# A ring of gathered expert rows, divided into 6 buffers of u rows and 10 of v rows

**Profiler page.** One profiled execution on the slowest core, in us unless ns is written; L12 is line 12 of the kernel. 1 busy time (PEld: TensorE's weight loads), 2 busy tenths in 40 slices (PEclk: granted clock), 3 DMA queues, 4 the chain that ended last, 5 costly groups with the idle time before them and its releaser, 6 DMA issues.

```text
span 3470.1 us, 35903 instructions
## 1 busy us (share of the span) xinstructions
PE 2497.6 (72%) x12243; PEld 1770.6 (51%) x12243; DVE 2254.4 (65%) x5362; ACT 2040.8 (59%) x3425; POOL 1200.9 (35%) x1054
## 2 busy tenths in 40 slices
PE   8878477778867677788776776788766876555565
PEld 2224245555554565555654664555655655554553
DVE  0132355666686886666877876766977877776774
ACT  0101156666595785666766865655966766665664
POOL 0000022343333443343443433433333334443442
PEclk9998688899979788899788888898888888776778
DMA  8746599999999999999999999999999999999997
GB/s 317 259 154 203 194 365 345 400 416 414 416 389 419 408 406 419 413 415 416 398 419 416 394 410 417 408 414 418 402 418 419 368 393 421 421 417 417 413 419 311
DMA packets 249207, 1326.03 MB, mean 382 GB/s; under 512 B 28352, under 2 KB 28848, under 8 KB 115648
## 3 DMA queue, kind: packets, MB, share of 16 engines
q0 software_dynamic: 149072, 1083.68, 76.3%
q1 hardware_dynamic: 99952, 240.05, 18.7%
HBM read 1309.55 MB, written 14.09 MB: 381 GB/s over the span
## 4 chain that ended last, share of the span: by engine, by line
DMA 36%; PE 21%; ACT 16%; DVE 14%; issue 4%; POOL 3%; POOLq 0%; DVEq 0%; PEldq 0%; ACTq 0%
DMA pr_ring<-uv,pr_expert 30%; PE pairA L1346 9%; ACT pr_ring L1111 8%; DVE pr_ring L1636 7%; PE pairS L1152 4%; PE pairS L1135 4%; POOL pr_ring L933 3%; DMA sb_w<-w_out 2%; ACT pr_act_h L1107 2%; DMA sb_w<-w_pq 2%; ACT L1104 2%; DMA sb_w<-w_in 1%; PE bank L1135 1%; ACT L1057 1%; PE bank L1287 1%
## 5 line engine op out<-in xcount | busy, mean ns | idle before, releaser
L933 POOL DMA_INDIRECT pr_ring<-uv,pr_expert x1024 | 1177.0, 1149 | 1982.0 <-PE pairA L1346 1701.5
L1346 PE MATMUL pairA<-sb_ident,pr_ring 128*128 128x128 f32 x8192 | 1291.0, 325 | 785.9 <-ACT pr_ring L1111 771.2
L1636 DVE CUSTOM_DVE_ANT_0 pr_ring<-pr_ring,pr_h 128x1024 f32<-128x1024 f32 x1024 | 1240.5, 1224 | 664.9 <-DMA pr_ring<-uv,pr_expert 652.1
L1346 PEld LDWEIGHTS pairA<-sb_ident,pr_ring 128*128 128x128 f32 x8192 | 1164.2, 170 | 984.5 <-ACT pr_ring L1111 913.5
L1111 ACT ACTIVATE pr_ring<-pr_ring,pr_act_h 128x1024 f32<-128x1024 f32 x1024 | 1120.1, 1141 | 16.7
L1104 ACT ACTIVATE pr_act_h<-pr_dot 128x2 f32<-128x2 f32 x512 | 104.0, 203 | 924.5 <-DVE pr_dot L1636 923.2
L1135 PE MATMUL pairS<-sb_w,pr_hT 128*128 128x512 f32 x560 | 277.4, 629 | 27.5 <-DMA sb_w<-w_in 20.4
L1107 ACT ACTIVATE pr_act_h<-pr_act_h,pr_gate_h 128x1 f32<-128x1 f32 x1024 | 245.9, 287 | 16.8
L1135 PEld LDWEIGHTS pairS<-sb_w,pr_hT 128*128 128x128 f32 x560 | 106.3, 204 | 133.9 <-issue 108.0
L1104 ACT ACT_TABLE_LOAD x130 | 166.8, 1283 | 11.7 <-DVE pr_dot L1636 9.5
L1135 PE MATMUL bank<-sb_w,pr_sp 128*128 128x512 f32 x336 | 157.9, 592 | 0.0
(11 more groups left out here) (308 smaller groups left out, 2120.5 us busy)
## 6 DMA issues: line engine op xcount, KB each, us to landing
sb_w<-w_in SPq DMA_DIRECT2D x140, 512.0 KB, 11.5
sb_w<-w_out SPq DMA_DIRECT2D x64, 512.0 KB, 10.1
sb_w<-w_pq SPq DMA_DIRECT2D x64, 512.0 KB, 11.9
ad_w<-w_ada SPq DMA_DIRECT2D x12, 2048.0 KB, 8.0
pr_ring<-uv,pr_expert POOLq DMA_INDIRECT x1024, 12.5
sb_wd<-w_in SPq DMA_DIRECT2D x7, 2048.0 KB, 9.1
pr_rows<-h SPq DMA_DIRECT2D x10, 512.0 KB, 6.7
de_kv<-k_sel SPq DMA_DIRECT2D x4, 1024.0 KB, 12.1
```

The source lines that it names most:

```text
L933: pool.indirect_dma_start(ring[r][:], None, a["uv"], bass.IndirectOffsetOnAxis(ap=index, axis=0)).then_inc(s_g[r], 16)
L1346: last = pe.matmul(psA[:, k * P:(k + 1) * P], ring[s % RING][:, D + k * P:D + (k + 1) * P], ident[:], start=(h == 0 and s == 0 and k % 4 = ...
L1636: last = dve.tensor_tensor_reduce(ring[r][:, 0:D], ring[r][:, 0:D], h2[t % 2][:], 1.0, 0.0, ALU.mult, ALU.add, dot[:, s:s + 1])
```

**Timings so far.**

| what | value |
|---|---|
| median time of 3 executions | 3469.57 us |
| span of the profiled execution | 3470.1 us |
| its TensorE busy | 2497.6 us, 72% |
| its VectorE busy | 2254.4 us, 65% |
| its ScalarE busy | 2040.8 us, 59% |
| its GpSimd busy | 1200.9 us, 35% |
| DMA over the span | 1326.03 MB, mean 382 GB/s |
| the gather's share of the chain that ended last | 30% |

**Reference program.**

```python
def peer(xn, w_pq, sub_keys, peer_u, peer_v):
    def block(xb):                                    # 128 tokens
        ...
        top_s, top_pos = lax.top_k(cand, PEER_TOPK)   # 16 for each token and head
        eidx = jnp.take_along_axis(cidx, top_pos, axis=-1)
        g = jax.nn.softmax(top_s, axis=-1)
        u = jnp.take(peer_u, eidx, axis=0)
        a = jax.nn.gelu(jnp.einsum('thkd,td->thk', u, xb).astype(F32), approximate=False)
        vsel = jnp.take(peer_v, eidx, axis=0)
        return jnp.einsum('thk,thkd->td', (g * a).astype(xb.dtype), vsel)
```

**Modification.** The table of experts is viewed as 32768 rows of 4 KB: row 2e is u of expert e, row 2e+1 its v. Each slot is fetched by two indirect DMAs, one of 128 u rows into one of 6 buffers, one of 128 v rows into one of 10 buffers; the memory of the ring stays the same. A u buffer is handed back by the dot product (s_dot), a v buffer by TensorE (s_free). ScalarE and, for the sample tokens, TensorE wait for the v rows themselves. VectorE computes two index tables in place of one, four small operations in place of one cast; from the third head on it does so in the second group of the head before, behind a wait for ScalarE. The buffer `coef` moves into the memory of another one.

```diff
--- before.py
+++ after.py
@@ -38,7 +38,8 @@
 TOPK = 16
 NK = 128
 SLOTS = HP * TOPK
-RING = 8
+RING_U = 6
+RING_V = 10
 GRP = 2
 PAST = 1024
 BRANCHES = ((128, 1), (512, 4), (2048, 16))
@@ -669,7 +670,8 @@
         ssq, varq, stdq, rstdq = (st16[:, i, :] for i in range(4))
 
         iota = sb("iota", [P, TOPK])
-        ring = [sb(f"ring{i}", [P, 2 * D]) for i in range(RING)]
+        ring_u = [sb(f"ring_u{i}", [P, D]) for i in range(RING_U)]
+        ring_v = [sb(f"ring_v{i}", [P, D]) for i in range(RING_V)]
         h2 = [sb(f"h2_{i}", [P, D]) for i in range(2)]
         xmid = sb("xmid", [P, D])
         qT = sb("qT", [P, HP, P])
@@ -684,7 +686,8 @@
         key_f = sb("key_f", [P, 2, TOPK])
         pick = sb("pick", [P, 2, TOPK])
         expert_f = sb("expert_f", [P, TOPK])
-        expert = [sb(f"expert{u}", [P, TOPK], U32) for u in range(2)]
+        expert_u = [sb(f"expert_u{u}", [P, TOPK], U32) for u in range(2)]
+        expert_v = [sb(f"expert_v{u}", [P, TOPK], U32) for u in range(2)]
         delta = [sb(f"delta{u}", [P, TOPK]) for u in range(2)]
         gate_h = [sb(f"gate_h{u}", [P, TOPK]) for u in range(2)]
         gsum = [sb(f"gsum{u}", [P, 2]) for u in range(2)]
@@ -695,9 +698,10 @@
         gate_s = sb("gate_s", [ROWS_S, TOPK])
         gsum_s = sb("gsum_s", [ROWS_S, 2])
         expT_f = sb("expT_f", [P, B])
-        expT = sb("expT", [P, B], U32)
+        expT_u = sb("expT_u", [P, B], U32)
+        expT_v = sb("expT_v", [P, B], U32)
         gateT = sb("gateT", [P, B])
-        coef = sb("coef", [P, B, B])
+        coef = gk[:, 0:B * B].rearrange("p (b c) -> p b c", b=B)
         gt2s, xmid_s, y_s = x[0:B, :], sp[0][0:B, :], sp[1][0:B, :]
 
         yT = qk[:].rearrange("p (k i) -> p k i", k=KT)
@@ -760,7 +764,8 @@
         s_scc = sem("peer_scores_copied")
         s_scu = sem("peer_scores_used")
         s_top = sem("experts_chosen")
-        s_g = [sem(f"gathered{i}") for i in range(RING)]
+        s_gu = [sem(f"gathered_u{i}") for i in range(RING_U)]
+        s_gv = [sem(f"gathered_v{i}") for i in range(RING_V)]
         s_ge = sem("gates_exp")
         s_gn = sem("gates_normalised")
         s_dot = sem("dots")
@@ -929,26 +934,44 @@
 
         @block.gpsimd
         def _(pool):
-            def gather(r, index):
-                pool.indirect_dma_start(ring[r][:], None, a["uv"],
-                                        bass.IndirectOffsetOnAxis(ap=index, axis=0)).then_inc(s_g[r], 16)
+            rows_uv = a["uv"].rearrange("e (c d) -> (e c) d", c=2)
+
+            def gather_u(i, index):
+                pool.indirect_dma_start(ring_u[i % RING_U][:], None, rows_uv,
+                                        bass.IndirectOffsetOnAxis(ap=index, axis=0)).then_inc(s_gu[i % RING_U], 16)
+
+            def gather_v(i, index):
+                pool.indirect_dma_start(ring_v[i % RING_V][:], None, rows_uv,
+                                        bass.IndirectOffsetOnAxis(ap=index, axis=0)).then_inc(s_gv[i % RING_V], 16)
 
             pool.memset(va, 1.0).then_inc(s_init, 1)
             pool.memset(state[:], 0.0).then_inc(s_init, 1)
             pool.memset(gretT[:], 1.0).then_inc(s_init, 1)
+            def dots_before(i):
+
+                return (i // GRP + 1) if i < N * TOPK else N * GROUPS + (i - N * TOPK) + 1
+
             for n in range(N):
                 pool.wait_ge(s_top, n + 1)
                 for s in range(TOPK):
-                    if n * TOPK + s >= RING:
-                        pool.wait_ge(s_free, n * TOPK + s - RING + 1)
-                    gather(s % RING, expert[n % 2][:, s:s + 1])
+                    i = n * TOPK + s
+                    if i >= RING_U:
+                        pool.wait_ge(s_dot, dots_before(i - RING_U))
+                    gather_u(i, expert_u[n % 2][:, s:s + 1])
+                    if i >= RING_V:
+                        pool.wait_ge(s_free, i - RING_V + 1)
+                    gather_v(i, expert_v[n % 2][:, s:s + 1])
 
             pool.wait_ge(s_xl, 32 * HP)
-            pool.tensor_copy(expT[:], expT_f[:]).then_inc(s_sxT, 1)
-            pool.wait_ge(s_sxT, 1)
+            pool.tensor_scalar(expT_u[:], expT_f[:], 2.0, None, ALU.mult).then_inc(s_sxT, 1)
+            pool.tensor_scalar(expT_v[:], expT_f[:], 2.0, 1.0, ALU.mult, ALU.add).then_inc(s_sxT, 1)
+            pool.wait_ge(s_sxT, 2)
             for b in range(B):
-                pool.wait_ge(s_free, N * TOPK - RING + b + 1)
-                gather(b, expT[:, b:b + 1])
+                i = N * TOPK + b
+                pool.wait_ge(s_dot, dots_before(i - RING_U))
+                gather_u(i, expT_u[:, b:b + 1])
+                pool.wait_ge(s_free, i - RING_V + 1)
+                gather_v(i, expT_v[:, b:b + 1])
 
         @block.scalar
         def _(act):
@@ -1108,7 +1131,9 @@
                     last.then_inc(s_coef, 1)
                     act.wait_ge(s_coef, j + 1)
                     for s in range(q * GRP, q * GRP + GRP):
-                        last = act.activation(ring[s % RING][:, D:2 * D], ring[s % RING][:, D:2 * D], ACT.Identity,
+                        i = n * TOPK + s
+                        act.wait_ge(s_gv[i % RING_V], 16 * (i // RING_V + 1))
+                        last = act.activation(ring_v[i % RING_V][:], ring_v[i % RING_V][:], ACT.Identity,
                                               scale=act_h[:, s:s + 1])
                     last.then_inc(s_dg, 1)
                     if q == 2 and n + 1 < N:
@@ -1344,7 +1369,7 @@
                     for s in range(q * GRP, q * GRP + GRP):
                         for k in range(KT):
                             last = pe.matmul(psA[:, k * P:(k + 1) * P],
-                                             ring[s % RING][:, D + k * P:D + (k + 1) * P], ident[:],
+                                             ring_v[(n * TOPK + s) % RING_V][:, k * P:(k + 1) * P], ident[:],
                                              start=(h == 0 and s == 0 and k % 4 == 0), stop=False, is_transpose=True,
                                              skip_group_check=True)
                         last.then_inc(s_free, 1)
@@ -1357,10 +1382,12 @@
                 last = pe.transpose(psA[:, k * P:(k + 1) * P], yT[:, k, :], ident[:])
             last.then_inc(s_yb, 1)
             for b in range(B):
+                i = N * TOPK + b
                 pe.wait_ge(s_dgs, b + 1)
+                pe.wait_ge(s_gv[i % RING_V], 16 * (i // RING_V + 1))
                 for half in range(2):
                     last = pe.matmul(psS[0:B, half * 512:half * 512 + 512], coef[:, b, :],
-                                     ring[b][:, D + half * 512:D + half * 512 + 512],
+                                     ring_v[i % RING_V][:, half * 512:half * 512 + 512],
                                      start=(b == 0), stop=(b == B - 1), skip_group_check=True)
             last.then_inc(s_ysum, 1)
 
@@ -1603,11 +1630,15 @@
                 u = n % 2
                 if part == 1:
                     dve.wait_ge(s_scc, n + 1)
-                choose(part, P, sc, delta[u], expert_f)
+                if part < 8:
+                    choose(part, P, sc, delta[u], expert_f)
                 if part == 2:
                     dve.sem_inc(s_scu, 1)
-                if part == 7:
-                    dve.tensor_copy(expert[u][:], expert_f[:]).then_inc(s_top, 1)
+                if part == 8:
+                    step(dve.tensor_scalar(pick[:, 0, :], expert_f[:], 2.0, None, ALU.mult))
+                    step(dve.tensor_scalar(pick[:, 1, :], expert_f[:], 2.0, 1.0, ALU.mult, ALU.add))
+                    step(dve.tensor_copy(expert_u[u][:], pick[:, 0, :]))
+                    dve.tensor_copy(expert_v[u][:], pick[:, 1, :]).then_inc(s_top, 1)
 
             def gates(n):
                 u = n % 2
@@ -1619,9 +1650,8 @@
             assert PARTS == GROUPS
             pace = Pace(front())
             pace.upto(-1)
-            step(dve.memset(coef[:], 0.0))
             for n in range(2):
-                for part in range(PARTS):
+                for part in range(PARTS + 1):
                     choose_next(part, n)
                 if n == 0:
                     gates(0)
@@ -1631,9 +1661,10 @@
                 restart()
                 for q in range(GROUPS):
                     for s in range(q * GRP, q * GRP + GRP):
-                        r = s % RING
-                        dve.wait_ge(s_g[r], (n * (TOPK // RING) + s // RING) * 16 + 16)
-                        last = dve.tensor_tensor_reduce(ring[r][:, 0:D], ring[r][:, 0:D], h2[t % 2][:], 1.0, 0.0,
+                        i = n * TOPK + s
+                        r = i % RING_U
+                        dve.wait_ge(s_gu[r], 16 * (i // RING_U + 1))
+                        last = dve.tensor_tensor_reduce(ring_u[r][:], ring_u[r][:], h2[t % 2][:], 1.0, 0.0,
                                                         ALU.mult, ALU.add, dot[:, s:s + 1])
                     last.then_inc(s_dot, 1)
```

(11 more changed lines are left out.)

**Outcome.** The edit cost 4.2% of the run time.

The changed kernel takes 3618.45 us (median of 4 executions, 3608.97 to 3621.38), beside 3469.77 us (4 executions) for the kernel before, run with it: 1.0423 times as long, 95% interval 1.0408 to 1.0438, or 149 us slower.

The account below looks back on a forecast made before the run. The prediction took the DMA engines to bound the kernel before and GpSimd the changed one; packets and freer ring nearly cancel, so 3469.6 plus 88 and a few gives about 3560 us, range 3440 to 3680.

Parts of the forecast that it names:

- the step that was named: Expert phase: two gathers a slot cost GpSimd 2.92 us without waits, above the slot's 2.885 us, so GpSimd becomes the pace.
- 88 us for GpSimd: Gather issue on GpSimd: 0.085 us more a slot over 1032 slots, 88 us slower.
- nothing net for the packets: DMA queue: 149072 more packets cost at most 140 us, counted as 50, nearly cancelling the freer ring's gain of about 55.
- waits of 0.05 us: GpSimd, each slot: short extra waits for a free u buffer, then v buffer, raise 2.92 us to some 2.97.
- the comparison of means: Expert phase: GpSimd's 2.97 us a slot set against the slot's 2.885 us, 0.085 us more.
- the DMA floor: DMA engines, 700 to 3400 us: full at 411 GB/s, 2.885 us a slot; claimed to lie under GpSimd's new pace.
- a freer ring: Ring of gather buffers: reaching about 420 GB/s would save some 2% of 2700 us, about 55 us.
- The way that would have made it faster: Gathers: contention doesn't grow with their number, a pair costs 2.5 us, DMA stays at 420 GB/s; about 3425 us; faster 0.20.
- The four small VectorE operations: Index tables on VectorE: the added small operations fall into its idle time.
- The sixteen gathers for the sample tokens: Tail: sixteen gathers in place of eight add a few us.

**Why the kernel became slower, and how the prediction stood.**

**The main cause: a second gather instruction for each slot fills GpSimd.** A gather of 128 rows takes GpSimd the same time whether the rows have 8 KB (mean 1.159 us) or 4 KB (1.13 and 1.15 us), and 0.30 us passes before the next. Two for each slot are 2.88 us of work, where a slot took 2.885 us in all, on average, with the DMA engines as the limit. GpSimd went from waiting for buffers in 1503 of 2700 us to 207 us, and a slot went from 2.885 to 3.06 us. With the old ring kept and only each gather split in two, the kernel took 3637 us, 168 us over the 3469 us before; with only every second slot split, which leaves GpSimd 0.7 us a slot to spare, it lost only 29 us. GpSimd work of the same size without a packet more cost about 109 us, read between five small fills a slot (3520 us) and six (3595 us).

**Where it is lost: in the stretches without weights.** The 2.885 us are a mean. Where the weights' queue moved bytes too, a slot took 3.04 us in the kernel before (from 1500 to 1660 us), longer than GpSimd's 2.88. Where it moved none, the gathers had the DMA engines to themselves, and a slot took 2.49 us (from 1720 to 1760 us). That speed is what a GpSimd with 2.88 us of work takes away: in a stretch of the changed kernel without weights (from 1960 to 2000 us) a slot took 3.08 us, with GpSimd never waiting for a buffer. From 1500 to 2300 us the changed kernel has 9 slices of 20 us under 380 GB/s, where the kernel before has 3; in all 9 the gathers run back to back, and 7 have no byte of weights, the other two few.

**The direction was right, by the step that was named.** The prediction said that the DMA engines set the pace before, that the change moves the same bytes and so has little to win, and that two gathers for each slot, 2.92 us, would make GpSimd the pace. The 2.92 us measured 2.88.

**The size was too small: 88 us for GpSimd and nothing net for the packets, against 149 us measured.** The forecast put a slot at 2.97 us, with waits of 0.05 us; it took 3.06, 0.18 us above the work. The term that was mis-sized is what is lost beyond GpSimd's own work, and the step behind it is the comparison of means: it set GpSimd's 2.97 us against the mean of 2.885 us, with the DMA floor "under it". With the larger of the two taken stretch by stretch, the kernel before's own trace gives an estimate of 129 us for GpSimd's 2.89 us alone (in stretches of 50 us), where the means differ by next to nothing. The fills bear that out: at 2.73 us of GpSimd work, clearly below the mean of 2.885, they already cost 52 us, where the same estimate gives 60.

**The packets were priced somewhat low and wrongly struck from the sum.** The prediction took 50 us for them and set them off against a gain of 55 us from a freer ring. The steady DMA level fell by 2.4%, from 415.8 to 405.6 GB/s, which on 2.885 us is 0.07 us a slot, about 72 us over 1032 slots if the DMA engines alone were the limit. With every second slot split it fell by half as much. In the kernel that only splits the gathers, about 60 us are left beside GpSimd's share. The stretch-by-stretch estimate rises from 129 to 172 us when the DMA engines are taken as that much slower, beside the 168 us measured, so the packets can account for most of the rest. That is an estimate: no run separates them from the later landing of the second half. The Trainium skill, in "DMA: Bandwidth & Descriptors", section "Rules for kernel authors", asks for at least 1 MiB for each DMA at full bandwidth; the change halves 1 MiB to 512 KiB, and the trace agrees in direction, by 2.4%, though the change halves the rows along with the transfer.

**The freer ring exists and is small.** Given split gathers on both sides, the divided ring with 6 and 10 buffers is 19 us faster than the common one (3618 against 3637 us), and 7 and 9 buffers 55 us faster (3582 us). For the kernel before, one buffer less of eight costs 35 us. What the freer ring gave was thus a few tens of microseconds, and its entry price 168.

**The way that would have made it faster did not open.** It was that the long gathers come from contention that doesn't grow with their number, so that a pair costs 2.5 us. With twice the gathers the mean stayed 1.12 to 1.15 us, beside 1.159 before: the lengthening is per gather. The traces show what it goes with. A gather that starts while VectorE's dot product is running mostly ends 0.8 us after that dot product's end (309 of the 331 gathers over 1.1 us in the kernel before, 478 of 557 in the changed one). The dot products fill 42% of the time before and 40% after, so the same part of the gathers, 44%, starts inside one, however many there are. Gathers that start outside average 0.95 and 0.96 us; a pair of them with its gaps would be the 2.5 us of that path. The Trainium skill, in "GPSIMD Engine Reference", section "Key points", says that GpSimd shares its SBUF interfaces with VectorE, with contention from VectorE instructions that have two SBUF inputs. The dot product is one, with the u rows and the activations as its inputs, and the trace agrees: no run moves it away, but gathers that start inside it average 1.43 us (before) and 1.36 us (after), and those that start inside a VectorE instruction with one input (a reduction of 128x256) 0.94 us.

**What was left out did not matter.** Filling the index tables earlier, with three pairs of them, left the kernel at 3618 us. The four small VectorE operations themselves were not run alone; they are part of the 29 us of the kernel with every second slot split, so they can hardly cost more than that. The sixteen gathers for the sample tokens cost nothing visible: from their indices to the end of the span the kernels take 36 and 37 us. No variant that splits every slot came near the kernel before; the best, 7 u and 9 v buffers, is 3.2% slower than it.

**What to carry to other kernels.**

Before splitting a transfer so that its halves can be handed back separately, multiply the issuing engine's time for one issue, with its gap, by the new count and set it against the time of a step. Set it against the shortest steps, not the mean one: here the mean step was 2.885 us, but steps without other traffic took 2.49, and with 2.73 us of work on GpSimd the kernel already lost 1.6%. Where two limits trade places along the program, take the larger of the two in each stretch and add up; the larger of the means comes out too small. And measure early what the freed memory may be worth, by taking a buffer away from the kernel as it is: here that cost 35 us, a hint (not a proof, since a buffer more can be worth less or more than one less) that no regrouping of the ring would repay 168.

**What the runs showed of the hardware.**

- An indirect gather of 128 rows costs GpSimd 0.93 to 0.94 us at the least and 1.12 to 1.22 us on average, with 0.30 us to the next, and this doesn't depend on the rows being 8 KB or 4 KB.
- A gather that starts while VectorE runs the dot product (two 128x1024 f32 inputs from SBUF, 1.23 us) ends 0.79 to 0.83 us after that dot product's end, in 309 of the 331 gathers over 1.1 us before and 478 of 557 after; gathers that start outside one average 0.95 and 0.96 us.
- With 8 KB packets the 16 DMA engines moved about 416 GB/s in steady slices, with every second slot in 4 KB packets 411, with all slots 406. With 8 KB gathers alone on them, they moved 421 GB/s (from 1720 to 1760 us of the kernel before).
- A fill of 128x64 f32 on GpSimd, waited for by itself, takes 0.154 us and some 0.05 us more; the first gather behind such a chain comes after 0.57 us.
